# Decoder step on one core: the input stage's hook work reordered by query-key pairs, with a wide index rotation, grouped sample columns and strip scores

## The chip, the cores and the metric

One core of a Trainium2 chip runs the whole step in one launch. The metric is device time in microseconds, from the first to the last instruction of an execution; lower is better. Times of the trace are counted from the start of its span.

## What is computed

One step of a one-layer decoder for a prompt of 512 tokens and 8 sample sequences of one token each (width 1024, fp32), cut here to the part in question:

```python
z = rms_norm(x) @ w_in        # 31 column tiles: iq ik iw, aq ak av, mq mk mv mo
# group B, sparse attention: 4 heads x 128, index of 4 heads x 64
a_q, a_k = rope(rms_norm(aq)), rope(rms_norm(ak));  i_q, i_k = rope(iq), rope(ik)
score = einsum('bqh,bqhl->bql', iw, relu(einsum('bqhd,bld->bqhl', i_q, i_k)))
sel = top_k(score, 128 for the prompt, 256 for a sample over 1024 cached + 1 keys)
y_a = softmax(q . k[sel]) @ v[sel]     # cached k, v, index keys through a page table
# group A: mLSTM matrix memory, 4 heads x 128, chunks of 128
x = x + concat(y_m, y_a) @ w_out       # then cross-attention into 256 memory tokens, then a gated ConvFFN
```

The outputs are the two results and all new keys, values and states.

## The kernel before

**Stages.** The input stage multiplies 520 columns (512 prompt tokens and 8 samples, transposed) with 31 tiles of `w_in`. Then `pe_mixers`, `act_mixers` and `vec_mixers` finish attention, split its results, and run the mLSTM heads and the memory projections; output projection, cross-attention and FFN follow. Every engine has its own instruction stream, written out by hand; they meet at semaphores.

**A tile.** SP loads 512 KB of weights into one of two buffers (`raw`), ScalarE rounds them to the high part (`split_hi`, L2867), POOL subtracts to get the low part (L2829), TensorE runs 48 matmuls of 260 columns (`pe_product`, L240), and ScalarE copies the result out (L2902). `split_hi(n + 2)` is issued when tile n is done.

**Hooks.** After each quarter of a tile (12 matmuls) the three compute engines go through the same list `HOOKS[(tile, quarter)]` (`pe_hooks`, `act_hooks`, `vec_hooks`), each doing its part of a step. Quarter q of tile n is called quarter 4n + q below. ScalarE does the hooks of quarters 0 to 2 ahead of the next `split_hi` and those of quarter 3 behind it; what a hook waits for, everything behind it on its engine waits for. The steps are:
- `misc` turns the index tile to tokens; `vec_misc` rotates it tile by tile (L314 to L317, L554 to L559), and `act_gates` (L443) waits for its end. `idx_back` turns it back.
- `idx_score` and `idx_sel` score the keys for three of the prompt's query tiles and pick 128 each, in 16 rounds on VectorE (L587, L588), held as a mask in `selb`.
- `gather` fetches a quarter of the paged index keys (POOL, L812, at tiles 2, 8, 10, 12), transposes them (L378), scores them (L387) and leaves relu on ScalarE (L473). `sidx` puts the sample scores into rows; `rounds` picks 256 of them in 32 rounds of 8 (`vec_rounds`, L633 to L635).
- `turn` transposes a head of q, k or v to tokens (L409, the 8 sample columns by themselves L413); for q and k `act_head` norms it (L520 to L525), `rope` is `vec_head` (L714 to L717), `back` returns it (L421, L532). `head_s` and `back_s` do that for the samples (L687, L723, L724, L429).
- `att:i` is one of 18 pipelined steps of the prompt's attention over 16 (head, query tile) pairs: TensorE transposes the probabilities of pair i-1 (L956), scores pair i (L962) and multiplies pair i-2 with v (L970); VectorE scales pair i-1 (L999, L1000) and takes the maximum of pair i (L1008, L1010); ScalarE exponentiates (L986).
- `ml_prep` makes the mLSTM gates' sums (L1175, L1182).

In the input stage TensorE's side paths share four PSUM banks; `pe_bank` makes it wait until the last content of a bank has been read. Heads are turned from tile 12 on, all q before all k, and attention starts at quarter 82 (`if i == 0: pe.wait_ge(back_ready, 2 * H)`); 14 of its 18 steps lie in the input stage, the other four are the first work of the mixers, with the merge of the samples' selection (`vec_sidx_merge`, `vec_sidx_lookup`, L653 to L681) between them, before the memory tokens are transposed (`pe_mem_in`, L892), `pe_satt_rows` takes the found rows, and `pe_satt_k` (L1073) opens the loop over mLSTM heads.

## Time and profile before

| what | value |
|---|---|
| three runs | 1315.08, 1311.58, 1314.11 us; median 1314.11 |
| profiled execution | 1311.92 us, span 1310.2 us |
| TensorE | 1141.1 us busy (87%), 7911 matmul instructions, mean granted clock 0.909 |
| VectorE, ScalarE, POOL | 569.5, 498.8, 398.7 us busy |
| HBM | 111.81 MB read, 9.27 MB written |

The profile is of one execution. Busy time counts each engine by itself; an engine that is idle may wait for another or have nothing to do. PEclk is the share of TensorE's full clock that was granted: 1.00 is 2.4 GHz, 0.50 is 1.2 GHz, and what lies between is a mean over time at both. In lists of waits the instruction that waited stands left of the arrow and what released it on the right; in a timeline the idle time before a piece stands in brackets.

### The profile page before, as it was taken

The page shows a single profiled execution, that of the slowest core. Times are in us where ns is not written, and L with a number is a line of the kernel's source. Part 1 is how long each engine was busy: PE and PEld are TensorE (multiplying, and loading weights), DVE is VectorE, ACT ScalarE, POOL GpSimd, SP SyncE. Part 2 cuts the span into 40 slices and gives each one's busy share as a digit, 9 for nine tenths or more (in the row PEclk, how much of TensorE's full clock was granted, in tenths as well). Part 3 has the DMA queues.
Part 4 walks back from the last instruction along what each step waited for, and adds up shares of the span by engine and source line. Part 5 has one row for each costly group of instructions (what it writes and reads, how often), then busy time and mean ns, then how long its engine had stood idle before and what let it go on. Part 6 is the DMA issues. An engine that isn't in the chain of part 4 may idle for free.

```text
span 1310.2 us, 20055 instructions
## 1 busy us (share of the span) xinstructions
PE 1141.1 (87%) x7911; PEld 1002.7 (77%) x7911; DVE 569.5 (43%) x1069; ACT 498.8 (38%) x966; POOL 398.7 (30%) x200
## 2 busy tenths in 40 slices
PE   3878897877776896999978999969999999999997
PEld 3766887777763445778978976716999999998997
DVE  3326965865465676446232146351333434430000
ACT  5132336533234463243133543221455455443122
POOL 2221212222111212552322224510444444343442
PEclk9979779989896678897999999977999999999999
DMA  5221211231111214563451215660233323322332
GB/s 145 67 53 49 67 47 49 74 90 50 46 52 43 69 56 148 149 174 113 143 180 49 64 34 193 241 207 3 88 88 96 90 86 96 94 79 80 89 94 87
DMA packets 165332, 121.83 MB, mean 93 GB/s; under 512 B 7383, under 2 KB 154421, under 8 KB 164974
## 3 DMA queue, kind: packets, MB, share of 16 engines
q1 hardware_dynamic: 149536, 96.35, 24.7%
q10 hardware_dynamic: 12848, 14.08, 3.3%
q0 software_dynamic: 2880, 10.49, 3.0%
q8 instruction: 43, 0.70, 0.2%
q14 instruction: 25, 0.20, 0.1%
HBM read 111.81 MB, written 9.27 MB: 92 GB/s over the span
## 4 chain that ended last, share of the span: by engine, by line
PE 49%; issue 8%; DVE 6%; ACT 3%; DMA 3%; POOL 1%; ACTq 0%; SPq 0%; DVEq 0%; POOLq 0%
PE PS L240 32%; PE PS L1977 3%; PE PS L921 2%; DMA raw<-in_w_cv 1%; PE PS L2449 1%; PE PS L1937 1%; PE PS L1923 1%; POOL wlo L1685 1%; PE PS L1223 1%; PE PS L1906 1%; DMA out_s_c<-cb 1%; PE PS L1233 1%; DMA ckv<-in_cache_mem_v 1%; PE PS L1265 1%; PE PS L1235 1%
## 5 line engine op out<-in xcount | busy, mean ns | idle before, releaser
L1685 POOL TENSOR_TENSOR wlo<-raw,whi 128x1024 fp32r<-128x1024 f32 x84 | 201.1, 2395 | 393.1 <-ACT whi L840 393.1
L240 PE MATMUL PS<-ahi,whi 128*128 128x260 f32 (+1 forms) x1408 | 298.7, 294 | 15.5 <-POOL wlo L2829 9.9
L240 PE MATMUL PS<-alo,whi 128*128 128x260 f32 (+1 forms) x1408 | 290.1, 288 | 0.0
L240 PE MATMUL PS<-ahi,wlo 128*128 128x260 f32 (+1 forms) x1408 | 289.8, 288 | 0.0
L240 PEld LDWEIGHTS PS<-ahi,whi 128*128 128x128 f32 (+1 forms) x1408 | 225.0, 195 | 18.7 <-POOL wlo L2829 10.1
L840 ACT CAST whi<-raw 128x1024 fp32r<-128x1024 f32 x108 | 113.1, 1048 | 305.6 <-PE PS L240 254.7
L240 PEld LDWEIGHTS PS<-alo,whi 128*128 128x128 f32 (+1 forms) x1408 | 224.2, 194 | 0.0
L240 PEld LDWEIGHTS PS<-ahi,wlo 128*128 128x128 f32 (+1 forms) x1408 | 223.3, 194 | 0.0
L2829 POOL TENSOR_TENSOR wlo<-raw,whi 128x1024 fp32r<-128x1024 f32 (+1 forms) x31 | 73.4, 2369 | 283.0 <-ACT whi L2867 283.0
L2576 DVE SCALAR_TENSOR_TENSOR PS<-ub,cw,PS 128x512 f32<-128x512 f32 x44 | 33.2, 755 | 157.3 <-ACT PS L2554 157.3
L240 PE MATMUL PS<-gHi,whi 128*128 128x260 f32 x352 | 71.1, 283 | 0.0
L240 PE MATMUL PS<-gHi,wlo 128*128 128x260 f32 x352 | 70.8, 282 | 0.0
L240 PE MATMUL PS<-gLo,whi 128*128 128x260 f32 x352 | 70.7, 282 | 0.0
L854 POOL TENSOR_TENSOR wlo<-raw,whi 128x1024 fp32r<-128x1024 f32 x18 | 43.2, 2404 | 68.4 <-ACT whi L840 68.1
L2867 ACT CAST whi<-raw 128x1024 fp32r<-128x1024 f32 (+1 forms) x31 | 32.1, 1037 | 78.8 <-PE PS L240 78.5
L2668 DVE TENSOR_TENSOR xT<-xT,PS 128x520 f32 x8 | 5.6, 697 | 122.8 <-PE PS L240 122.8
L240 PEld LDWEIGHTS PS<-gLo,whi 128*128 128x128 f32 x352 | 54.3, 188 | 0.0
L240 PEld LDWEIGHTS PS<-gHi,whi 128*128 128x128 f32 x352 | 54.2, 188 | 0.1
L240 PEld LDWEIGHTS PS<-gHi,wlo 128*128 128x128 f32 x352 | 54.2, 188 | 0.0
L921 PE MATMUL PS<-hmhi,whi 128*128 128x256 f32 x128 | 41.6, 325 | 5.7 <-ACT mv_t L937 3.0
L921 PE MATMUL PS<-hmlo,whi 128*128 128x256 f32 x128 | 39.4, 308 | 0.0
L921 PE MATMUL PS<-hmhi,wlo 128*128 128x256 f32 x128 | 39.3, 307 | 0.0
(519 smaller groups left out, 1919.8 us busy)
## 6 DMA issues: line engine op xcount, KB each, us to landing
raw<-in_w_up SPq DMA_DIRECT2D x44, 512.0 KB, 3.8
raw<-in_w_in SPq DMA_DIRECT2D x30, 512.0 KB, 3.8
ckv<-in_cache_mem_v SPq DMA_DIRECT2D x8, 1024.0 KB, 5.5
raw<-in_w_down SPq DMA_DIRECT2D x16, 448.0 KB, 3.9
raw<-in_w_ck SPq DMA_DIRECT2D x8, 512.0 KB, 4.4
raw<-in_w_cv SPq DMA_DIRECT2D x8, 512.0 KB, 5.6
raw<-in_w_out SPq DMA_DIRECT2D x8, 512.0 KB, 4.1
ckv<-in_cache_mem_k ACTq DMA_DIRECT2D x4, 1024.0 KB, 8.2
```

The source lines that it names most:

```text
L240: ins = nc.tensor.matmul(out[0:m, half, 0:HALF], w[:, s, k, 0:m], x[:, k0 + k, half * HALF:(half + 1) * HALF], start=(first and k == 0 and ...
L840: nc.scalar.copy(whi[:, s], raw[:, s]).then_inc(hi_full[s], 1)
L854: nc.gpsimd.tensor_tensor(wlo[:, s], raw[:, s], whi[:, s].bitcast(F32), ALU.subtract).then_inc(split_full[s], 1)
L921: m = nc.tensor.matmul(PJ[1][:, s, 0:NMEM], w[:, s, k, :], x[:, k, :], start=(k == 0 and j == 0), stop=(k == KT - 1 and j == 2))
L1223: nc.tensor.matmul(pe_bank(pe, 2 + st % 2)[:, 0:n], z_m[:, H + h, st * P:(st + 1) * P], z_m[:, h, st * P:SEQ], start=True, stop=True).then ...
L1233: nc.tensor.matmul(nd[:, 0, s * P:SEQ], mv_tok[:, s, h * DH:(h + 1) * DH], dd[:, s % 2, 0:n], start=(s == 0), stop=(s == NTT - 1))
L1235: nc.tensor.matmul(nd[:, 1, s * P:SEQ], ones[:], dd[:, s % 2, 0:n], start=(s == 0), stop=(s == NTT - 1)).then_inc(nd_done, 1)
L1685: nc.gpsimd.tensor_tensor(wlo[:, s], raw[:, s], whi[:, s].bitcast(F32), ALU.subtract).then_inc(split_full[s], 1)
L1977: m = nc.tensor.matmul(PJ[o][:, half, 0:2 * P], w[:, k, o * P:(o + 1) * P], x[:, 4 * part + k, half * 2 * P:(half + 1) * 2 * P], start=(k ...
L2576: V(v.scalar_tensor_tensor(c, ub[:, s, r, 1:1 + SEQ], cw[:, 1, f:f + 1], c, ALU.mult, ALU.add))
L2829: g.tensor_tensor(wlo[:, s, :, 0:w], raw[:, s, :, 0:w], whi[:, s, :, 0:w].bitcast(F32), ALU.subtract).then_inc(split_full[s], 1)
L2867: a.copy(whi[:, s, :, 0:w], raw[:, s, :, 0:w]).then_inc(hi_full[s], 1)
```

## The change

The list of hooks is written anew, and some steps with it:
- Heads are turned in pairs (q0, k0, q1, k1, ...) from quarter 38; a head's `back` stands at least three quarters behind its `turn`. Attention waits only for its own pair, starts at quarter 57 (tile 14) and has all 18 steps, three quarters apart, in the input stage. `rt` holds q in one half and k in the other, so one semaphore replaces `rt_stored`'s two.
- `vec_misc` rotates the prompt's four token tiles in five wide operations instead of 24; `idx_back` moves from quarter 22 to 19, and the gates become a step of their own at quarter 22.
- `gather` transposes 128 columns at a time (two keys of a page); its scores become a step two quarters later, in which a sample takes a strip of 32 output partitions: 8 matmuls with the query (`iqS`, two keys' halves in 32 columns) standing and 128 columns moving. The weighting by head, before on VectorE, is done in `sidx` by eight matmuls with `wsel`, which `idx_back` makes from `lw` and `selB`. `vec_sample_sel` prepares these ahead of the tiles.
- The sample columns are turned by group of four heads (`samp`, one copy out) instead of with each head.
- `rounds` come singly, every second quarter from 56. `mem_sq` and `mem_scale` and the merge of the selection (`sidx_merge`, quarter 121) leave the mixers for the hooks; the squares are written to `tk` instead of PSUM. The mixers begin with `pe_mem_in`.

ScalarE's side of `gather`, `gscore`, `samp` and `sidx` follows TensorE's; POOL's gathers stay at tiles 2, 8, 10 and 12.

```diff
-        HOOKS = {(3, 1): ["misc"], (5, 2): ["idx_back"], (5, 3): ["idx_score:1"], (6, 0): ["gather:0"], (6, 3): ["idx_score:2"],
-                 (7, 1): ["idx_sel:1"], (8, 2): ["idx_score:3"], (8, 3): ["idx_sel:2"], (9, 0): ["gather:1"], (9, 1): ["idx_sel:3"], (9, 2): ["tables"],
-                 (11, 0): ["gather:2"], (13, 0): ["gather:3"], (14, 0): ["sidx"], (26, 0): ["ml_prep"],
-                 (19, 1): ["turn:mq0"], (20, 2): ["turn:mq1"], (21, 1): ["turn:mq2"], (21, 2): ["turn:mq3"]}
-
-        def at(n, q, step):
-            HOOKS.setdefault((n, q), []).append(step)
-
-        for g, first in (("aq", 12), ("ak", 16)):
+        HOOKS = {}
+
+        def at(quarter, *steps):
+            HOOKS.setdefault(divmod(quarter, 4), []).extend(steps)
+
+        at(13, "misc")
+        at(19, "idx_back")
+        at(21, "idx_score:1")
+        at(22, "gates")
+        at(23, "idx_score:2", "idx_sel:1")
+        at(31, "idx_score:3", "idx_sel:2")
+        at(36, "tables")
+        for c, quarter in enumerate((24, 33, 41, 49)):
+            at(quarter, f"gather:{c}")
+            at(quarter + 2, f"gscore:{c}")
+        for h, (turn, rope_q, back) in enumerate((((38, 42), (39, 43), (45, 47)), ((52, 55), (54, 56), (58, 61)),
+                                                  ((62, 65), (64, 67), (68, 71)), ((74, 77), (76, 79), (80, 83)))):
+            for g, name in enumerate(("aq", "ak")):
+                at(turn[g], f"turn:{name}{h}")
+                at(rope_q[g], f"rope:{name}{h}")
+                at(back[g], f"back:{name}{h}")
+        at(43, "idx_sel:3")
+        at(53, "sidx")
+        for g, quarters in (("av", (48, 59, 73, 86)), ("mk", (89, 94, 98, 103)), ("mv", (106, 109, 112, 116))):
             for h in range(H):
-                at(first + h, 0, f"turn:{g}{h}")
-                at(first + h, 2, f"rope:{g}{h}")
-                at(first + h + 1, 1, f"back:{g}{h}")
-            at(first + H - 1, 3, f"head_s:{g}")
-            at(first + H + (g == "ak"), 1, f"back_s:{g}")
-        for g, first in (("av", 17), ("mk", 21), ("mv", 25)):
-            for h in range(H):
-                at(first + h, 3, f"turn:{g}{h}")
-        ATT_FIRST = 14
-        for i in range(ATT_FIRST):
-            at((82 + 3 * i) // 4, (82 + 3 * i) % 4, f"att:{i}")
-        for n in range(14, 31):
-            at(n, 1, f"rounds:{1 if n < 16 else 2}")
+                at(quarters[h], f"turn:{g}{h}")
+        for g, quarter in (("aq", 55), ("ak", 70), ("av", 82), ("mq", 88), ("mk", 101)):
+            at(quarter, f"samp:{g}")
+        for g, quarter in (("aq", 85), ("ak", 92)):
+            at(quarter, f"head_s:{g}")
+            at(quarter + 6, f"back_s:{g}")
+        for i in range(H * NTT + 2):
+            at(57 + 3 * i, f"att:{i}")
+        for i in range(TOPK_S // 8):
+            at(56 + 2 * i, "rounds:1")
+        at(114, "ml_prep")
+        for i in range(2):
+            at(115 + 2 * i, f"mem_sq:{i}")
+            at(119 + i, f"mem_scale:{i}")
+        at(121, "sidx_merge")
...
         def pe_idx_back(pe):
 
-            pe.wait_ge(m_rot_ready, NTT + 1)
+            pe.wait_ge(m_rot_ready, 1)
             for f in range(3):
                 bank = pe_bank(pe, f % 2)
                 for tt in range(NTT):
                     m = nc.tensor.transpose(bank[:, tt * P:(tt + 1) * P], m_rot[:, tt, f * P:(f + 1) * P], ident[:])
                 m.then_inc(bank_full[f % 2], 1)
             bank = pe_bank(pe, 1)
-            for h in range(H):
-                m = nc.tensor.transpose(bank[0:D_IDX, h * B:(h + 1) * B], ms_rot[:, h * D_IDX:(h + 1) * D_IDX],
-                                        ident[0:B, 0:B])
+            pe.wait_ge(m_rot_ready, 2)
+            for t in range(H + 1):
+                m = nc.tensor.transpose(bank[:, t * B:(t + 1) * B], ms_rot[:, t * D_IDX:(t + 2) * D_IDX], ident[0:B, 0:B])
             m.then_inc(bank_full[1], 1)
+            pe.wait_ge(selB_ready, 1)
             pe.wait_ge(iwm_ready, 1)
-            m = nc.tensor.matmul(pe_bank(pe, 0)[:, 0:B * H], ones[0:B, :], tiny[0:B, 64:96], start=True, stop=True)
+            bank = pe_bank(pe, 0)
+            for r in range(2):
+                m = nc.tensor.matmul(bank[:, r * 64:(r + 1) * 64], lw[:, r].rearrange("b g x -> b (g x)"),
+                                     selB[:].rearrange("b g s c -> b (g s c)"), start=True, stop=True)
...
             pe.wait_ge(sg_full, 16 * (c + 1))
-            for g in range(4):
-                bank = pe_bank(pe, g % 2)
+            for g in range(2):
+                bank = pe_bank(pe, g)
                 for r in range(8):
-                    m = nc.tensor.transpose(bank[0:D_IDX, r * D_IDX:(r + 1) * D_IDX],
-                                            sg[:, (g * 8 + r) * D_IDX:(g * 8 + r + 1) * D_IDX], ident[0:B * NPG, 0:B * NPG])
-                m.then_inc(bank_full[g % 2], 1)
-            pe.wait_ge(ikc_full, 4 * (c + 1))
+                    m = nc.tensor.transpose(bank[:, r * B * NPG:(r + 1) * B * NPG], sg[:, (g * 8 + r) * P:(g * 8 + r + 1) * P],
+                                            ident[0:B * NPG, 0:B * NPG])
+                m.then_inc(bank_full[g], 1)
+
+        def pe_gather_score(pe, c):
+
+            pe.wait_ge(ikc_full, 2 * (c + 1))
+            bank = pe_bank(pe, 2)
+            for b in range(B):
+                r, g = 32 * (b % 4), b // 4
+                m = nc.tensor.matmul(bank[r:r + 32, g * P:(g + 1) * P], iqS[:, b, :], ikc[:, :, b * NPG:(b + 1) * NPG],
+                                     start=True, stop=True)
+            m.then_inc(bank_full[2], 1)
+
+        def pe_sidx(pe):
+
+            pe.wait_ge(rls_ready, 4)
...
-            for c in range(4):
-                m = nc.tensor.transpose(bank[0:2 * B, c * P:(c + 1) * P], s_sum[:, c].rearrange("p g b -> p (g b)"), ident[:])
+            for r in range(2):
+                for n, (g, s) in enumerate(((0, 0), (0, 1), (1, 0), (1, 1))):
+                    keys = rl_s[:, s].rearrange("p c (x q) -> p (c x) q", q=NPG)[:, :, 4 * g:4 * g + 4]
+                    m = nc.tensor.matmul(bank[0:2 * B, r * 256:(r + 1) * 256], wsel[:, r, g, s], keys,
+                                         start=(n == 0), stop=(n == 3))
...
-            if name[:2] != "mq":
-                bank = pe_bank(pe, 0)
-                for tt in range(NTT):
-                    m = nc.tensor.transpose(bank[:, tt * P:(tt + 1) * P], z[:, tt * P:(tt + 1) * P], ident[:])
-                m.then_inc(bank_full[0], 1)
-            if name[:2] != "mv":
-                i = 0 if name[:2] == "mk" else 1
-                nc.tensor.transpose(pe_bank(pe, i)[0:B, 0:P], z[:, SEQ:T], ident[:]).then_inc(bank_full[i], 1)
+            bank = pe_bank(pe, 0)
+            for tt in range(NTT):
+                m = nc.tensor.transpose(bank[:, tt * P:(tt + 1) * P], z[:, tt * P:(tt + 1) * P], ident[:])
+            m.then_inc(bank_full[0], 1)
...
+        def pe_samp(pe, g):
+
+            bank = pe_bank(pe, 0)
+            for h in range(H):
+                tile_ready(pe, f"{g}{h}")
+                n = TI[f"{g}{h}"]
+                z = z_a[:, n - 3] if n < 15 else z_m[:, n - 15]
+                m = nc.tensor.transpose(bank[0:B, h * DH:(h + 1) * DH], z[:, SEQ:T], ident[:])
+            m.then_inc(bank_full[0], 1)
...
+            j = 2 * h + g
...
-            for tt in range(NTT + 1):
-                prompt = tt < NTT
-                x, rot, w = (m_tok[:, tt], m_rot[:, tt], P) if prompt else (ms_tok[:], ms_rot[:], B)
-                tab = rope_i[:, tt] if prompt else rope_is[:]
-                cos, sin = (tab[:, a].unsqueeze(1).to_broadcast([w, 5, D_IDX // 2]) for a in range(2))
-                V(rope(halves(x[:, 0:ROT], 5), halves(m_tmp[0:w, 0], 5), halves(m_tmp[0:w, 1], 5),
-                       halves(rot[:, 0:ROT], 5), cos, sin))
-                V(v.tensor_copy(rot[:, ROT:ROT + D_IDX], rot[:, H * D_IDX:ROT]), m_rot_ready)
-                if prompt:
-                    V(v.tensor_copy(iw_tok[:, tt], x[:, ROT:ROT + H]))
-                V(v.tensor_tensor(gt[0:w, tt], x[:, ROT + H:N_MISC], bif[0:w], ALU.add))
+            h2 = D_IDX // 2
+            cos, sin = (rope_i[:, :, a].unsqueeze(2) for a in range(2))
+            V(v.tensor_tensor(m_rot[:, :, 0:ROT].rearrange("p t (g d) -> p t g d", d=h2),
+                              m_tok[:, :, 0:ROT].rearrange("p t (g d) -> p t g d", d=h2),
+                              cos.to_broadcast([P, NTT, 10, h2]), ALU.mult))
+            x, t, r = (y.rearrange("p t (h a d) -> p t h a d", h=5, a=2) for y in (m_tok[:, :, 0:ROT], m_tmp[:], m_rot[:, :, 0:ROT]))
+            for a in range(2):
+                V(v.tensor_tensor(t[:, :, :, a], x[:, :, :, 1 - a], sin.to_broadcast([P, NTT, 5, h2]), ALU.mult))
+            for a, op in enumerate((ALU.subtract, ALU.add)):
+                V(v.tensor_tensor(r[:, :, :, a], r[:, :, :, a], t[:, :, :, a], op))
+            V(v.tensor_copy(m_rot[:, :, ROT:ROT + D_IDX], m_rot[:, :, H * D_IDX:ROT]), m_rot_ready)
...
-                if i == 0:
-                    pe.wait_ge(back_ready, 2 * H)
+                if qt == 0:
+                    pe.wait_ge(back_ready, 2 * h + 2)
...
         def pe_mixers(pe):
-            for i in range(ATT_FIRST, N_ATT + 2):
-                pe_att(pe, i)
-                if i == ATT_FIRST:
-                    pe_sidx_merge(pe)
...
         def act_mixers(act):
-            for i in range(ATT_FIRST, N_ATT + 2):
-                act_att(act, i)
-                n = i - ATT_FIRST
-                if n < 2:
-                    act_mem_square(act, n)
-                elif n < 4:
-                    act_mem_scale(act, n - 2)
...
         def vec_mixers(dve):
-            vec_sidx_halves(dve)
-            for i in range(ATT_FIRST, N_ATT + 2):
-                vec_att(dve, i)
-                if i == ATT_FIRST:
-                    vec_sidx_merge(dve)
-                elif i == ATT_FIRST + 1:
-                    vec_sidx_lookup(dve, 1, 4)
-                elif i == ATT_FIRST + 2:
-                    vec_sidx_lookup(dve, 4, NPG)
```

## Rows read from the trace of the kernel before

**Rows 1.** Windows of L240 alone: stretch, length, busy times, PEclk, DMA share, GB/s.
```profile
50.97:59.86 8.89, 8.89 (x72) 8.68 (x72) 1.00 0.20 57
98.50:102.70 4.20, 4.20 (x19) 4.20 (x20) 0.50 0.02 4
51.00:208.00 157.00, 76.23 (x528) 73.56 (x528) 0.78 0.19 49
```

**Rows 2.** Windows of all engines: PE, PEld, DVE, ACT, POOL busy, PEclk, DMA.
```profile
59.86:69.74 9.88, 0.00 (x0) 0.00 (x0) 8.58 (x26) 3.50 (x6) 2.40 (x2) 0.62 0.00 0
86.42:98.50 12.08, 9.52 (x65) 8.95 (x65) 0.89 (x3) 4.10 (x5) 0.00 (x0) 0.63 0.16 43
347.14:389.80 42.66, 37.26 (x277) 35.59 (x277) 23.85 (x64) 14.12 (x30) 7.27 (x3) 0.94 0.20 62
389.80:421.00 31.20, 15.18 (x52) 10.76 (x52) 17.13 (x47) 14.38 (x26) 4.72 (x2) 0.62 0.11 34
```

**Rows 3.** Waits from 60 to 372: total us, times, longest.
```profile
ACT tiny L443 <- DVE tiny L563: 13.9, 1, 13.9
...
PE PS L421 <- ACT rw L525: 8.3, 6, 1.7
```

**Rows 4.** Timeline of VectorE at the start of the index rotation.
```profile
51.76 0.32 DVE L314 TENSOR_TENSOR m_tmp<-m_tok,rope_i 128x160 f32<-128x160 f32 x1 [19.42 <-ACTq L438]
```

**Rows 5.** Timeline from 182: a POOL subtraction beside VectorE.
```profile
182.02 2.35 POOL L2829 TENSOR_TENSOR wlo<-raw,whi 128x1024 fp32r<-128x1024 f32 x1 [3.94 <-ACT whi L2867]
182.08 2.85 DVE L714 TENSOR_TENSOR rw<-rw,rope_g 128x512 f32<-128x512 f32 x1
...
184.96 0.69 DVE L716 TENSOR_TENSOR rw<-rw,rope_g 128x512 f32<-128x512 f32 x1
```

**Rows 6.** Groups of TensorE, 48 to 421: busy, mean ns, idle before.
```profile
L387 PE MATMUL PS<-iqS,ikc 64*128 64x4 f32 x128 | 27.9, 352 | 5.6 <-ACTq L472 5.6
...
L378 PE MATMUL PS<-ident,sg 64*64 64x64 f32 x128 | 11.1, 239 | 8.7 <-ACT ikc L470 5.6 <-ACT tk L464 2.9
```

**Rows 7.** Timeline of TensorE, an attention step at 380.
```profile
379.61 0.65 PE L956 MATMUL PS<-ident,aw 128*128 128x128 f32 x4 [1.62 <-DVE aw L1000]
...
380.33 0.83 PE L970 MATMUL PS<-aw,av_tok 128*128 128x128 f32 x6
```

**Rows 8.** The tile sg: its four gathers, issue to landing.
```profile
DMA to landing us min/median/max: 5.1/5.8/6.6
```

**Rows 9.** Timeline of VectorE: first selection round, and the tables after the last.
```profile
111.32 0.43 DVE L587 MAX8 tiny<-tk 128x8 f32<-128x256 f32 x1
...
178.40 0.89 DVE L700 TENSOR_TENSOR rope_g<-rope_m,qg 128x256 f32<-128x256 f32 x2
```

**Rows 10.** Timeline of VectorE: maximum of a step, and two rounds.
```profile
373.39 0.69 DVE L1008 CUSTOM_DVE_ANT_0 aw<-PS,selb 128x512 f32<-128x512 f32 x1 [2.24 <-PE PS L962]
...
374.31 0.68 DVE L633 MAX8 svals<-srow 16x8 f32<-16x513 f32 x1
...
376.59 0.68 DVE L633 MAX8 svals<-srow 16x8 f32<-16x513 f32 x1
```

**Rows 11.** Timeline of VectorE: from the start of `head_s` to the next round.
```profile
220.07 0.68 DVE L723 TENSOR_TENSOR hs_tmp<-sw 8x512 f32<-8x512 f32 x1
...
228.97 0.68 DVE L633 MAX8 svals<-srow 16x8 f32<-16x513 f32 x1
```

**Rows 12.** Timeline of TensorE: `ml_prep`, and the first sample key row.
```profile
334.16 0.28 PE L1175 MATMUL PS<-gt,tri 128*128 128x4 f32 x2
...
338.35 0.72 PE L1182 MATMUL PS<-ident,ab 128*4 128x128 f32 x4 [0.72 <-ACT rows L1187]
...
428.52 2.07 PE L1073 MATMUL PS<-sw,rowsel 8*128 8x512 f32 x2 [2.91 <-DVE hmlo L907]
```

**Rows 13.** Timeline of VectorE: first and last operation of merge and lookup.
```profile
398.86 0.68 DVE L653 COPY srow<-PS 8x512 f32<-8x512 f32 x1 [1.92 <-PE PS L641]
...
414.89 0.28 DVE L681 COPY rowf<-srow 8x256 f32<-8x256 f32 x1
```

170 lines of the change are left out of this document (95 added, 75 removed).

## The prediction

> **What bounds the kernel now.** I read the windows by stage first. The input stage (tiles 0 to 30) and the attention and selection steps behind it run until 421 of 1310.2 us; everything later is untouched, so only that part can pay. TensorE is the engine that sets its length, but not by its products: in 157 us from 51 to 208 the products (L240) are busy for 76.2 us [rows 1], while a quarter of a tile, 12 matmuls, takes 8.89/6 = 1.48 us where the clock is full (2.4 GHz) and 19 matmuls take 4.2 us where it is at half [rows 1]. The rest is hook work between the quarters, waits, and half clock. The engine windows show two such places: 9.9 us with no matmul at all, and a gather step of 12.1 us at a mean clock of 0.63; and the tail from 389.8 to 421.0, where TensorE is busy 15.2 of 31.2 us [rows 2]. The waits name the releasers [rows 3]: ScalarE stood 13.9 us for VectorE's index rotation before it split the next weight; `pe_back` waits 8.3 us in 6 goes, 1.4 each, for the head that ScalarE is still reading out of the same bank.
>
> **The change, part by part.** The unit is the quarter at full clock, 1.45 us (between 1.40 and 1.48). First stretch: quarters 14 to 57 (from 51.0, before at about 207.6: tile 14's second quarter).
> - *Gates moved from 13 to 22, wide rotation.* The split of tile 5 no longer stands behind the rotation: the 9.9 us without a matmul [rows 2] go. What is late next is `idx_back`, moved up from quarter 22 to 19, which is reached at 59.9. The rotation starts at 51.8 [rows 4]. A multiply over 160 elements takes 0.32 us [rows 4], one over 512 takes 0.69 [rows 5], so some 1.05 ns an element and 0.15 of start: one pass over 1280 is 1.5 us, four over 640 are 0.83 each, with copies 5.3 us: ready at 57, the sample rows at 59.5. That fits, but only just. What could spoil it is in [rows 5]: a VectorE multiply that started 0.06 us behind POOL's subtraction took 2.85 us instead of 0.69. One such block makes the rotation ready at 59.2, two would cost TensorE 1.6 us. The Trainium skill (SBUF — State Buffer, section on the two separate sides) says the port pair is an exclusive lock: the later one, if both inputs lie in SBUF, waits for the whole of POOL's instruction. By that rule five wide passes could each be hit, and the sum would lose up to 9 us; the trace agrees on the length of one block (2.35 us of POOL), but POOL runs one such subtraction a tile, so at most two fall in. The sum takes none.
> - *Gathers.* Four gathers cost TensorE 11.1 + 8.7 us (transposes, and idle before them) and 27.9 + 5.6 us (the 64x4 scores) [rows 6]: 53.3. Afterwards 16 transposes instead of 32, 1.1 us a gather (11.1/8 is 1.4, at a clock that was partly half), without a wait between (each bank once), and, two quarters later, 8 matmuls of 128 columns. The near rows are the attention's 128-column products, 0.2 us each (6 instructions, two to a product, in 0.83 us with their tail [rows 7]); the far end is the old 0.44 us each. 8 x 0.2 = 1.6 us. Four times 2.7 is 10.8: saved 42.5 (35 by the far end). The gather's transfer lands 5.8 us after its issue [rows 8]; POOL issues it behind the split of tiles 8, 10, 12, some 4.5 us (ScalarE's rounding, the subtraction of 2.35 [rows 5], its issue) after quarter 27, 35 or 43, so it lands by about 10.3 us; the nearest user is quarter 41, six quarters, a `gscore` and a turn (10.9 us) after 35: hidden, with nothing to spare.
> - *Half clock.* 528 products in 76.2 us against 528 x 0.121 = 63.9: 12.3 us, which I count as gone with the idle places that the half-clock stretches followed.
> - *Against that:* `sidx` becomes eight 256-column products, at twice the 0.2 us 3.4 us with its tail, for 0.6 before; it and `samp:aq` (same quarter as `turn:ak1`) meet bank 0 while a head is read out. ScalarE needs 1.45 + 1.4 = 2.9 us for that [rows 3], so 1.5 and 3.3 us. Two more turns and backs, 1.3. `back:aq0` at 45 waits for VectorE, 3.5. Together 12.6.
> Sum 9.9 + 42.5 + 12.3 - 12.6 = 52 us: quarter 57 is over at 155.5. VectorE has its own floor there: from the first selection to the tables it needs 178.4 - 111.3 = 67.1 us [rows 9] without a wait, tables and three ropes 10.3 more; starting at 76 it has `rope:aq1` done at 153.4, just ahead of `back:aq1`. Here it becomes the bound, beside TensorE.
>
> Second stretch: attention steps 0 to 17 at quarters 57 to 108, one each three quarters. Neither engine can run ahead: TensorE's transposes need `att_p` of VectorE's step, VectorE's maximum needs the score issued behind them. So each interval is the longer of two sums. TensorE: three quarters 4.35, the step 1.3 (379.61 to 381.16, less 0.25 of tail that overlaps what follows [rows 7]), a turn or back 0.6: 6.5. VectorE: a round of `vec_rounds` is 376.59 - 374.31 = 2.28 us [rows 10]; a step is 1.5 us waiting for TensorE (2.24 in [rows 10], of which 0.7 was a busy bank), 0.9 from the maximum to the next round [rows 10], 0.7 scaling (an estimate from the same size of row): 3.1. Rounds come every second quarter, so intervals hold one (5.4) and two (7.7) in turn.
> - seven with one round: TensorE's 6.5, 45.5; two with one round in which a head was turned one quarter ahead of the step (65, 77), so that bank 0 is busy for 1.3 more, 7.8: 15.6.
> - two with two rounds 7.7, two with a turned head and another turn or back (62, 74) 8.5: 32.4; two with a rope (three passes of 0.69 and their gaps, 2.2 [rows 5]) 9.9: 19.8.
> - two with `head_s`: 228.97 - 220.07 = 8.9 us [rows 11] on VectorE: 16.6 each, 33.2. Before it stood where TensorE did not wait for attention; now it stands between steps.
> Sum 146.5, and 4 for half clock after the two long waits: step 17 at 306. Quarters 109 to 118 with three turns and `ml_prep` (4.9: 334.16 to 339.07 [rows 12]) 21.2; 119 to 121 4.4: 332. The merge matmul 0.9 (an estimate: two passes of 512 columns, twice a 260-column product's 0.12 each, and the way to VectorE). Then VectorE's merge and lookup, 398.86 to 415.2 [rows 13] less the 5 us in which it served or awaited attention: 11.3, rows found at 344. TensorE meanwhile ends tile 30 and the memory transposes (7.7 us) and waits 4 us. From `satt_rows` to L1073, 0.5 + 7.0 us, nothing changes: 351.7, before 428.5 [rows 12]. `mem_square` and the scale are hidden beside tiles 28 to 30; if memory lands late ScalarE stands some 4 us, with no split behind it, so nothing. The attention tail is thus not free of cost: it is in the intervals above.
>
> **Sum:** 428.5 - 351.7 = 77 us, of the profiled execution's 1311.9 (span 1310.2) leaves 1235; the median of the runs is 2.2 above it, so **1236 us**.
>
> **Rivals.**
> - *Full overlap, 0.17.* The lock-step costs nothing and VectorE alone sets the second stretch: 32 rounds 73.0, 16 steps 49.6, five ropes 11, two `head_s` 18, `ml_prep` 5.2, merge 11.6, the merge matmul and the way to L1073 8.9: 177.3 from 153.4, so 330.7 instead of 351.7: 1215. For it: that is within 10% of the 196 us of the interval sum. Against: the one-round intervals are TensorE's.
> - *Tight lock-step and half clock left, 0.20.* The half clock comes back at the share of the old early stretch (mean 0.78, so 44% of the time [rows 1]): 44 quarters x 0.44 x 1.16 us = 22 us (12 matmuls at half are 2.65, at full 1.48), or each of 17 intervals loses 1.3 to a blocked scaling [rows 5]. 1258.
> - *Slower, 0.03.* TensorE waits a little for VectorE at every step, and the clock stays at half through the whole stage: 110 quarters x 1.16 = 128 us more than forecast, 1364. It decides once 77/128 = 60% of the quarters run at half. For it: every stretch with a low clock in [rows 2] follows or holds a wait. The Trainium skill (TensorE: Matmul & The Clock Gate, section "What's actually happening") says that the throttled state is the default and activity releases it; by that rule a stage full of short waits could be this case. Against: 347 to 390, with its waits for attention, keeps a mean of 0.94 [rows 2]. Work hidden behind VectorE makes the price smaller, so 1364 is its upper end.
> - *Nothing comes through, 0.02.* VectorE is late by so much that `rows_found` stands where it did; 1314. Against: its whole busy time after quarter 57 is 177 us of 220.
>
> **How the numbers follow.** Forecast 0.58, with its own bounds 1222 to 1250 (gather products at the far end +8, a blocked rotation +2, one-round intervals at VectorE's 5.4 -8). The two neighbours stretch it to 1210 to 1262, which leaves out the 0.05 of the far cases and some 0.07 of each neighbour's own spread. A measurement of this kernel tells about 0.3%, 4 us, from no change. Faster 0.95, same 0.02, slower 0.03, which are the cases above.
>
> **What would show it.** No wait of L240 for POOL near 60; gathers near 1.1 us and their scores near 1.6; the end of tile 14 near 156 instead of 208; attention steps 6.5 and 7.7 us apart in turn, two near 16; VectorE busy over 80% from 90 to 345; mean clock of 50 to 300 near 0.95; the L1073 product first at 350. Wrong would be: steps evenly 9 us or more apart, a clock near 0.8, TensorE waiting for POOL's split because ScalarE stands in a hook, or a gap before the mixers of over 10 us.

## The result, and the profile after

Four executions of each kernel were timed.

| | before | after | forecast |
|---|---|---|---|
| median (lowest to highest), us | 1313.28 (1311.58 to 1315.08) | 1249.57 (1247.38 to 1251.62) | 1236 (1210 to 1262) |
| ratio, 95% interval | | 0.9514 [0.9491, 0.9538] | 0.941 |
| profiled execution's span, us | 1310.2 | 1245.6 | 1233.4 |
| mean granted clock | 0.909 | 0.931 | |

The time falls by 63.7 us; 77 were forecast. Five points on the way show where the forecast and the run part. "End" is the span; the last column but one is the start of TensorE's first sample key row (L1073 before, L1140 after), behind which the code is the same in both kernels. The execution profiled is the fastest of the four of the kernel after, 2.2 us below their median.

| us from the start | step 0 of attention | step 17 | row numbers found | first sample key row | end |
|---|---|---|---|---|---|
| forecast | 155.5 | 306 | 344 | 351.7 | 1233.4 |
| after | 165.5 | 319.6 | 364.2 | 372.0 | 1245.6 |
| late by | 10.0 | 13.6 | 20.2 | 20.3 | 12.2 |

So 10.0 us are lost before attention starts, 3.6 in it, 2.5 from step 17 to the merge matmul (347.7 against 306 + 21.2 + 4.4 = 331.6), 4.1 from there to the row numbers, and 8.1 come back behind the first key row.

**First stretch.** Windows of L243 alone in the kernel after (length, busy PE and PEld, PEclk, DMA share, GB/s), the answer to the third line of [rows 1]:

```profile
49.40:167.30 117.90, 77.71 (x540) 73.44 (x540) 0.91 0.27 71
```

540 products at 0.121 us would be 65.3 us. The difference is 12.4 us, as many as the 12.3 of before, which the sum had counted as half clock and as gone. It isn't all half clock. The same windows, cut to single pieces of products between two hooks:

```profile
102.50:105.70 3.20, 3.14 (x24) 2.93 (x24) 1.00 0.02 5
119.10:120.85 1.75, 1.68 (x12) 1.50 (x12) 1.00 1.02 289
64.40:70.00 5.60, 5.45 (x24) 5.25 (x24) 0.53 0.26 66
129.80:135.10 5.30, 5.21 (x24) 5.05 (x24) 0.56 0.26 54
```

At full clock a piece of 12 is busy for 1.68 us and not for 12 x 0.121 = 1.45, one of 24 for 3.14: each piece pays some 0.23 at its ends, and the 22 pieces of this stretch some 5.0. Half clock falls on four pieces of 24 (from 64.4, 96.7, 129.8 and 161.0: 5.45, 4.66, 5.21 and 4.66), 7.4 us over 3.14 each. Before, with 13 pieces, the same split leaves some 9 us. So of the half clock under the products only some 2 us went. That on the other work and on idle time went for the most part: a mean clock of 0.78 over the 157 us of before is 69 us at half clock, one of 0.91 over 117.9 is 21 us.

The gathers came out better than forecast. Groups of TensorE from 49 to 375, of the kernel after, against [rows 6]:

```profile
L402 PE MATMUL PS<-ident,sg 64*128 64x64 f32 x64 | 4.8, 225 | 0.6 <-DMA sg<-in_cache_idx_k,pidx 0.6
L423 PE MATMUL PS<-rl_s,wsel 128*16 128x256 f32 x16 | 3.6, 379 | 1.7 <-ACT rw L565 1.7
L412 PE MATMUL PS<-ikc,iqS 128*32 128x128 f32 x64 | 2.6, 279 | 0.0
```

53.3 us became 4.8 + 0.6 + 2.6 = 8.0: a gather's transposes take 1.2 and its scores 0.65 (1.1 and 1.6 forecast). The transfer was late once, by 0.6.

At tile 5 no product waits for POOL any more, but `idx_back`, reached at 58.2, does. Timeline of VectorE and then of POOL, kernel after, at the rotation:

```profile
50.33 1.49 DVE L590 TENSOR_TENSOR m_rot<-m_tok,rope_i 128x1280 f32<-128x1280 f32 x1 [17.70 <-ACTq L472]
51.86 1.69 DVE L595 TENSOR_TENSOR m_tmp<-m_tok,rope_i 128x640 f32<-128x640 f32 x2
53.58 3.75 DVE L597 TENSOR_TENSOR m_rot<-m_rot,m_tmp 128x640 f32<-128x640 f32 x2
57.36 0.29 DVE L598 COPY m_rot<-m_rot 128x256 f32<-128x256 f32 x1
...
59.64 2.48 DVE L337 TENSOR_TENSOR ms_rot<-m_tmp 8x160 f32<-8x160 f32 x1
```

```profile
53.85 2.80 POOL L2875 TENSOR_TENSOR wlo<-raw,whi 128x1024 fp32r<-128x1024 f32 x1 [5.80 <-ACT whi L2913]
59.60 2.34 POOL L2875 TENSOR_TENSOR wlo<-raw,whi 128x1024 fp32r<-128x1024 f32 x1 [2.96 <-ACT whi L2913]
```

The two passes over 640 elements at 51.86 took 1.69 together, the same pair at 53.58, the second of which met POOL's subtraction, 3.75; a pass over 160 elements that began 0.04 us behind POOL took 2.48 instead of 0.31, ending 0.18 behind POOL. The prompt's part was ready at 57.6 (forecast 57 to 59.2), the sample rows only at 62.3 (forecast 59.5). Timeline of TensorE, same place:

```profile
58.20 1.03 PE L373 MATMUL PS<-ident,m_rot 128*128 128x128 f32 x8
60.56 0.65 PE L373 MATMUL PS<-ident,m_rot 128*128 128x128 f32 x4 [1.32 <-ACT iqT L483]
62.48 0.44 PE L378 MATMUL PS<-ident,ms_rot 8*128 8x8 f32 x5 [1.27 <-DVE ms_rot L603]
63.46 1.08 PE L384 MATMUL PS<-selB,lw 8*128 8x64 f32 x4 [0.54 <-issue]
```

3.1 us of small waits, where the sum had none; half clock follows them.

**Attention.** Waits of TensorE from 49 to 375, kernel after (total us, times, longest), the answer to the second line of [rows 3]:

```profile
PE PS L1023 <- DVE aw L1067: 33.4, 7, 9.3
PE PS L1090 <- DVE rowf L730: 9.6, 1, 9.6
PE PS L455 <- DVE rt L766: 4.6, 1, 4.6
PE PS L446 <- ACT rw L565: 4.1, 1, 4.1
```

L1023 is the transpose of the probabilities that VectorE has scaled (L1067): the lock-step that was forecast. Timeline of TensorE at steps 2, 3, 4, 11 and 13:

```profile
179.11 0.41 PE L1023 MATMUL PS<-ident,aw 128*128 128x128 f32 x2 [1.69 <-ACT rw L565]
...
187.66 0.55 PE L1023 MATMUL PS<-ident,aw 128*128 128x128 f32 x3 [2.53 <-DVE aw L1067]
...
199.63 1.11 PE L1023 MATMUL PS<-ident,aw 128*128 128x128 f32 x4 [5.38 <-DVE aw L1067]
...
260.89 0.69 PE L1023 MATMUL PS<-ident,aw 128*128 128x128 f32 x2 [8.59 <-DVE aw L1067]
...
284.80 1.12 PE L1023 MATMUL PS<-ident,aw 128*128 128x128 f32 x4 [9.33 <-DVE aw L1067]
```

The intervals were 6.0, 7.6, 8.6, 12.0, 8.6, 8.5, 8.6, 12.1, 8.5, 15.0, 7.9, 16.0, 7.7, 7.6, 5.9, 7.7 and 5.9: 154.1 us. The two of 12 hold a rope and two rounds (9.9 forecast, one of the rope's passes taking 2.71 at 192.4 beside POOL's subtraction), the 15.0 and 16.0 `head_s` (16.6 forecast). POOL's subtraction is met more often than that once: passes of 0.69 us last 2.14 at 181.08, 2.71 at 192.41, 2.13 at 218.76, 2.79 at 231.54 and 2.71 at 273.51, and one of 0.41 lasts 2.46 at 254.17. Together that is 11.1 us, and all six lie on the critical chain of this stretch. The sum had no term for them. Windows of all engines, kernel after (PE, PEld, DVE, ACT, POOL busy, PEclk, DMA), against [rows 2]:

```profile
166.00:250.00 84.00, 65.04 (x481) 61.49 (x480) 57.22 (x131) 38.43 (x111) 16.66 (x7) 0.94 0.19 53
250.00:306.00 56.00, 37.26 (x273) 34.88 (x272) 38.25 (x87) 16.75 (x36) 9.51 (x4) 0.85 0.18 54
306.00:350.00 44.00, 41.53 (x317) 38.82 (x315) 24.74 (x57) 18.10 (x29) 9.58 (x4) 0.92 0.26 79
350.00:372.00 22.00, 11.30 (x45) 6.16 (x43) 20.01 (x45) 9.06 (x17) 9.21 (x6) 0.72 0.31 88
```

Neither engine is full in the first two lines: each waits for the other in turn. VectorE was to be busy over 80% from 90 to 345 and is busy for 188.0 of those 255 us, 74%; the mean clock from 50 to 300 is 0.90, where 0.95 was expected.

**Merge and lookup.** Timeline of VectorE, kernel after, against [rows 13]:

```profile
348.87 0.68 DVE L702 COPY srow<-PS 8x512 f32<-8x512 f32 x1 [5.67 <-PE PS L690]
...
353.71 2.35 DVE L725 TENSOR_SCALAR srow<-rowf,tiny 8x256 f32<-8x256 f32 x1
356.09 2.32 DVE L727 TENSOR_SCALAR srow<-rowf,tiny 8x256 f32<-8x256 f32 x1
...
358.89 0.34 DVE L727 TENSOR_SCALAR srow<-rowf,tiny 8x256 f32<-8x256 f32 x1
```

The same instruction takes 0.34 us by itself and 2.35 and 2.32 while POOL runs two subtractions for the memory weights (353.54 to 358.26). That is 4.0 of the 4.1 us of this stretch, and it is part of the 9.6 us that TensorE waits for the rows. Where the merge falls at another time the blocks can be missed. VectorE's same chain in e9, from its first operation to its last:

```profile
306.66 0.68 DVE L702 COPY srow<-PS 8x512 f32<-8x512 f32 x1 [6.72 <-PE PS L690]
...
317.63 0.28 DVE L730 COPY rowf<-srow 8x256 f32<-8x256 f32 x1
```

It takes 11.3 us there, the figure of the forecast, with no operation stretched, against 15.2 in the kernel after. The Trainium skill ("SBUF — State Buffer", section "Who interferes with whom") counts the copy and the tensor-scalar form among the operations that can take the port pair shared with GpSimd, beside those with two SBUF inputs. The trace agrees: this one has a single wide input. The prediction had weighed that lock at the rotation and, in a rival, at the scaling, and had no term for it here.

**Behind it.** From the first key row to the end the kernel before took 881.7 us and the one after 873.6. The code is the same; see e7. Some 1 us of the 8.1 can be the choice of execution: the one profiled before lies 1.4 us below its median, the one after 2.2.

### The profile page after: what moved, and what is told of

Read it like the earlier page. It is cut to its first block, busy times and chain, and to the rows that moved or that the text cites. A ratio compares the mean times of both kernels' runs of the same rounds, so it can differ in the third digit from the quotient of the medians.

```text
span 1245.6 us, 19773 instructions
## 1 busy us (share of the span) xinstructions
PE 1100.2 (88%) x7798; PEld 964.9 (77%) x7798; DVE 571.0 (46%) x1048; ACT 485.3 (39%) x943; POOL 399.4 (32%) x200
## 4 chain that ended last, share of the span: by engine, by line
PE 65%; DVE 16%; issue 9%; ACT 6%; DMA 2%; POOL 2%; ACTq 1%; DVEq 0%; POOLq 0%; SPq 0%
PE PS L243 42%; PE PS L2023 3%; PE PS L988 3%; DVE tk L647 1%; PE PS L2495 1%; DVE tiny L646 1%; PE PS L1983 1%; PE PS L1969 1%; PE PS L1458 1%; POOL wlo L1731 1%; PE PS L1289 1%; PE PS L1952 1%; PE PS L1029 1%; DVE sidx L683 1%; DMA ckv<-in_cache_mem_v 1%
## 5 line engine op out<-in xcount | busy, mean ns | idle before, releaser
L243 PE MATMUL PS<-ahi,whi 128*128 128x260 f32 (+1 forms) x1408 | 298.4, 294 | 5.6 <-POOL wlo L1731 3.6
L243 PE MATMUL PS<-alo,whi 128*128 128x260 f32 (+1 forms) x1408 | 288.4, 287 | 0.0
L243 PE MATMUL PS<-ahi,wlo 128*128 128x260 f32 (+1 forms) x1408 | 288.2, 287 | 0.0
L243 PEld LDWEIGHTS PS<-ahi,whi 128*128 128x128 f32 (+1 forms) x1408 | 223.4, 194 | 10.2 <-issue 9.2
L243 PEld LDWEIGHTS PS<-alo,whi 128*128 128x128 f32 (+1 forms) x1408 | 222.5, 193 | 0.0
L243 PEld LDWEIGHTS PS<-ahi,wlo 128*128 128x128 f32 (+1 forms) x1408 | 221.8, 192 | 0.0
L243 PE MATMUL PS<-gHi,whi 128*128 128x260 f32 x352 | 71.1, 283 | 0.0
L243 PE MATMUL PS<-gHi,wlo 128*128 128x260 f32 x352 | 70.8, 282 | 0.0
L243 PE MATMUL PS<-gLo,whi 128*128 128x260 f32 x352 | 70.7, 282 | 0.0
L921 POOL TENSOR_TENSOR wlo<-raw,whi 128x1024 fp32r<-128x1024 f32 x18 | 43.2, 2404 | 58.1 <-ACT whi L907 57.7
L243 PEld LDWEIGHTS PS<-gLo,whi 128*128 128x128 f32 x352 | 54.3, 188 | 0.0
L243 PEld LDWEIGHTS PS<-gHi,whi 128*128 128x128 f32 x352 | 54.2, 188 | 0.1
L243 PEld LDWEIGHTS PS<-gHi,wlo 128*128 128x128 f32 x352 | 54.2, 188 | 0.0
L1023 PE MATMUL PS<-ident,aw 128*128 128x128 f32 x40 | 9.1, 337 | 38.0 <-DVE aw L1067 33.4
```

What stands on the lines that cost most here:

```text
L243: ins = nc.tensor.matmul(out[0:m, half, 0:HALF], w[:, s, k, 0:m], x[:, k0 + k, half * HALF:(half + 1) * HALF], start=(first and k == 0 and ...
L921: nc.gpsimd.tensor_tensor(wlo[:, s], raw[:, s], whi[:, s].bitcast(F32), ALU.subtract).then_inc(split_full[s], 1)
```

## The experiments

All are edits of the kernel after but e11. "Key row" is again the start of the first sample key row.

| run | median us | ratio to before [95%] | step 0 | step 17 | key row | key row to end |
|---|---|---|---|---|---|---|
| before | 1313 | | | | 428.5 | 881.7 |
| after | 1249.57 | 0.9514 [0.9491, 0.9538] | 165.5 | 319.6 | 372.0 | 873.6 |
| e1 gates back | 1251.42 | 0.954 [0.95, 0.9581] | 165.6 | 322.0 | 374.5 | 875.3 |
| e2 old gathers | 1292.73 | 0.9844 [0.9802, 0.9887] | 207.5 | 364.3 | 416.8 | 875.7 |
| e3 late attention | 1248.92 | 0.9515 [0.9475, 0.9554] | 208.0 | 353.6 | 365.4 | 882.8 |
| e4 round inside | 1235.77 | 0.9427 [0.9387, 0.9467] | 165.9 | 304.4 | 355.8 | 874.7 |
| e5 filled waits | 1245.36 | 0.9491 [0.9475, 0.9507] | 159.2 | 316.1 | 368.6 | 871.4 |
| e6 waits moved | 1246.26 | 0.9492 [0.9463, 0.9521] | 150.8 | 318.1 | 370.5 | 873.7 |
| e7 merge earlier | 1250.89 | 0.9517 [0.9497, 0.9538] | 166.4 | 322.5 | 369.3 | 882.8 |
| e8 narrow rotation | 1256.59 | 0.9577 [0.9546, 0.9609] | 170.4 | 327.0 | 379.5 | 875.0 |
| e9 moved, rounds inside | 1227.12 | 0.9353 [0.9325, 0.9381] | 147.5 | 296.5 | 348.8 | 876.5 |
| e10 filled, rounds inside | 1227.56 | 0.9359 [0.9321, 0.9396] | 160.0 | 300.6 | 353.1 | 873.7 |
| e11 gates alone (on before) | 1308.91 | 0.9974 [0.9957, 0.9991] | | | 426.1 | 883.4 |
| e12 all, filled | 1219.56 | 0.9286 [0.9257, 0.9315] | 155.8 | 299.2 | 344.7 | 878.3 |

**e1, the gates back at quarter 13.**

```diff
-        at(22, "gates")
+        at(13, "gates")
```

> The changed kernel, with the gates' exponential and logarithm back at quarter 13, behind the index rotation. Theory A (the split of tile 5 stood behind that wait on ScalarE): the rotation now ends near 60 instead of 65, so TensorE stands some 4 to 6 us with no product after idx_back, where the old kernel stood 9.9; 1250 becomes 1254 to 1256. Rival B (the wide rotation alone had already removed the wait, moving the gates did nothing): within 1 us of 1250.

1.9 us more, and the intervals of the two ratios overlap. The waits at `idx_back` only changed shape. Timeline of TensorE in e1:

```profile
62.74 1.11 PE L373 MATMUL PS<-ident,m_rot 128*128 128x128 f32 x4 [3.63 <-ACT iqT L483]
```

3.63 us in one piece for ScalarE, against 1.32 + 1.27 + 0.54. With the wide rotation and `idx_back` where they are, the place of the gates is worth next to nothing.

**e11, the gates moved in the kernel before, and nothing else.**

```diff
-        HOOKS = {(3, 1): ["misc"], (5, 2): ["idx_back"], (5, 3): ["idx_score:1"], (6, 0): ["gather:0"], (6, 3): ["idx_score:2"],
+        HOOKS = {(3, 1): ["misc"], (5, 2): ["gates", "idx_back"], (5, 3): ["idx_score:1"], (6, 0): ["gather:0"], (6, 3): ["idx_score:2"],
...
+                elif what == "gates":
+                    vec_gates(dve)
```

> The kernel before with one part of the change alone: the gates at quarter 22 instead of 13, so that VectorE's index rotation does not stand between ScalarE and its split of the next weight. Theory A: the 9.9 us in which TensorE had no matmul near 60 go, and nothing waits in their place, since idx_back at 22 needs the rotation only later: 1303 to 1306 against 1313. Rival B: the wait moves to idx_back at 22, or to ScalarE's copies there, as it did in the changed kernel with the gates put back, where the move was worth 1.9 us: 1309 to 1313.

4.3 us, between both. The wait of 9.9 for POOL is gone, and over half of it is back at once. Timeline of TensorE in e11:

```profile
68.08 2.96 PE L353 MATMUL PS<-ident,m_rot 128*128 128x128 f32 x12 [5.26 <-DVE ms_rot L556]
```

So the 9.9 us were for the most part the price of a rotation that is late, whoever waits for it; the move by itself has 4.3 of them.

**e8, the rotation tile by tile again**, at its new place.

```diff
-                              cos.to_broadcast([P, NTT, 10, h2]), ALU.mult))
...
+            for tt in range(NTT):
+                cos, sin = (rope_i[:, tt, a].unsqueeze(1).to_broadcast([P, 5, h2]) for a in range(2))
+                V(rope(halves(m_tok[:, tt, 0:ROT], 5), halves(m_tmp[:, 0], 5), halves(m_tmp[:, 1], 5),
+                       halves(m_rot[:, tt, 0:ROT], 5), cos, sin))
```

> The changed kernel with the index rotation done tile by tile again (four times as many instructions of a quarter of the width), at its new place at quarter 13. The wide rotation had its input from 50.3 to 57.6 with one block by POOL in it. Before, the same narrow rotation took VectorE from 51.8 past 62. Theory A: its instructions pay their start of some 0.15 us four times, so VectorE has it ready 3 to 6 us later than the wide one, TensorE's idx_back at 58 waits 3 to 6 us longer, and the total is 2 to 6 us more. Rival B: VectorE catches up, ScalarE was late for idx_back anyway (wait of 1.3 for iqT), so the total is within 2 us of 1250.

7.0 us more, a little above theory A's end. Waits of TensorE in e8:

```profile
PE PS L373 <- DVE m_rot L593: 6.3, 1, 6.3
```

The narrow passes last 0.33 us for 160 elements, 2.6 us for 1280; the wide one takes 1.49. POOL's subtraction stretched one of them and one copy (2.40 and 2.24 us). The narrow rotation meets two blocks in the prompt's part and the wide one only one, so up to 2 us of the 7.0 are that and not the width. e1 and e8 are measured in the same surroundings: the rotation's width carries most of the gain at this place, and the gates' move next to none of it.

**e2, the old gathers**: transposes of 64 columns, 64x4 scores, weighting on VectorE and the old `sidx`.

```diff
-            at(quarter + 2, f"gscore:{c}")
...
-            for g in range(2):
+            for g in range(4):
...
+            for b in range(B):
+                for pg in range(2):
+                    j = (pg * B + b) * H
+                    p0 = b * NPG + 4 * pg
+                    m = nc.tensor.matmul(bank[:, j:j + H], ikc[:, p0:p0 + 4, :].rearrange("d a r -> d (a r)"),
+                                         iqS[:, :, b], start=True, stop=True)
```

> The changed kernel, with the old gather: 32 transposes of 64 columns, scores as 64x4 products, head weights on VectorE, sidx by transposes. Theory A (the gather's work on TensorE was worth 40 to 45 us, and sidx gives back 3): 1285 to 1292, the four gathers at 11 to 13 us each. Rival B (VectorE is the bound of the first stretch from 76 on, so most of what the gathers save would be waited away): under 1270, with the wait for the first head's rotation gone instead.

43.2 us more, two thirds of the whole change. Groups of TensorE from 48 to 300 in e2:

```profile
L409 PE MATMUL PS<-iqS,ikc 64*128 64x4 f32 x128 | 27.3, 347 | 6.2 <-ACTq L510 6.2
L400 PE MATMUL PS<-ident,sg 64*64 64x64 f32 x128 | 10.5, 234 | 7.9 <-ACT ikc L508 4.3 <-DMA sg<-in_cache_idx_k,pidx 3.6
L428 PE MATMUL PS<-ident,s_sum 128*16 128x128 f32 x4 | 0.6, 271 | 1.7 <-ACT rw L569 1.7
```

27.3 + 6.2 + 10.5 + 7.9 = 51.9 against 8.0, less the 3 us by which the new `sidx` is longer: 40.9, and step 0 moves by 42.0. All of it arrives at the end (key row +44.9). The 64x4 scores ran at half clock (0.50 over 7.0 us from 85.7), the strips at full clock, so not all of this is the shape.

**e3, attention from quarter 82 again**, four steps at the head of each of the three mixers.

```diff
-        for i in range(H * NTT + 2):
-            at(57 + 3 * i, f"att:{i}")
+        for i in range(14):
+            at(82 + 3 * i, f"att:{i}")
...
+            for i in range(14, N_ATT + 2):
+                pe_att(pe, i)
```

> The changed kernel, with attention steps 0 to 13 at quarters 82 to 121 and 14 to 17 at the head of the mixers, all else in place. Theory A (a step costs the longer of two sums wherever it stands; early steps only fill quarters 57 to 81 and the tail has no products to hide its four steps): 10 to 20 us slower, 1260 to 1270. Rival B (moving attention forward is what gained most of the 64 us): 1290 or more. Rival C (placement is neutral, VectorE's total decides): within 5 us of 1250.

Nothing lost. TensorE gets to quarter 82 at 208, some 30 us earlier than with eight steps done on the way, and gives it back at the steps behind: its waits for VectorE at them sum to the same (34.4 us, longest 12.9). So attention's early start is worth nothing in the total: rival C. The key row is even 6.6 us earlier, and what follows 9.2 us longer (more on that in e7).

**e4, one round inside each of the steps 1 to 15**, between scaling and maximum, where VectorE waited for TensorE.

```diff
-        for i in range(TOPK_S // 8):
-            at(56 + 2 * i, "rounds:1")
+        for quarter in [56] + list(range(58, 106, 3)):
+            at(quarter, "rounds:1")
...
+                if i in range(1, 16):
+                    vec_rounds(dve, 1)
```

> The changed kernel, with one round of the selection moved inside each attention step 1 to 15, between the scaling that releases TensorE and the maximum that waits for TensorE; the other 17 rounds at quarter 56 and every third from 58 to 103. Theory A (lock-step: VectorE idles 1.7 to 4.4 us at each step for TensorE, and two-round intervals set the pace): plain intervals fall to 6.5 us, steps 0 to 17 take 154 - 15 = 139 us, and 1250 becomes 1230 to 1238. Rival B (TensorE's own pace and the busy bank set the intervals): no more than 3 us faster. Rival C (the maximum is now late, exponential and scaling with it, and TensorE waits longer): slower.

13.8 us less; steps 0 to 17 take 138.5 us instead of 154.1. Waits of TensorE from 49 to 375 in e4:

```profile
PE PS L1023 <- DVE aw L1067: 19.6, 7, 7.0
PE PS L1092 <- DVE rowf L730: 9.6, 1, 9.6
```

19.6 us of waiting instead of 33.4, the difference being the gain. The other side is VectorE's wait for the scores. Waits of VectorE from 165, first in the kernel after, then in e4:

```profile
DVE aw L1075 <- PE PS L1029: 31.3, 14, 3.6
```

```profile
DVE aw L1077 <- PE PS L1029: 1.5, 2, 0.8
```

This shows the lock-step at work: VectorE stood 2.2 us at each of 14 steps because nothing stood in its queue that could be done then. (In e4 another 10.4 us ahead of L1077, in 5 pieces, have no releaser in the trace.)

**e5, the idle places of the first stretch filled** with products whose result is not used.

```diff
+        def pe_fill(pe, n):
+            pe.wait_ge(bank_read[3], 1)
+            for _ in range(n):
+                nc.tensor.matmul(BANKS[3][:, 0:HALF], ahi[:, 0, 0:P], ahi[:, 0, 0:HALF], start=True, stop=True)
```

> The changed kernel with idle places of the first stretch filled: 9 products of 128x260 whose result nobody reads ahead of the second and the third bank of idx_back, 12 ahead of sidx, 30 ahead of samp:aq, 34 ahead of back:aq0; nothing is left out. In the changed kernel the 540 products of L243 between 49.4 and 167.3 us were busy 77.7 us, against 540 x 0.121 = 65.3 at full clock: 12.4 us of half clock that I had counted as gone. Theory A: the idle places just ahead of the half-clock stretches are what brings them. Then, with TensorE busy there, the mean clock of that stretch goes from 0.91 to 0.95 or more, the products are busy 66 to 71 us, and the first attention step starts 4 to 9 us earlier than 165.5; the total 4 to 9 us less, about 1243. Rival B: the half-clock stretches come from something else than these waits (they come anyway, at other places): clock 0.90 to 0.92, products still 76 to 79 us, total within 3 us of 1250 or a few us above it, because a filler runs past the end of the wait that it covers.

Windows of L243 alone in e5:

```profile
49.40:161.00 111.60, 71.17 (x540) 66.76 (x540) 0.98 0.29 75
```

The same 540 products in 71.2 us instead of 77.7, step 0 6.3 us earlier: theory A. Less the 5.0 us of the pieces' ends, under 1 us of half clock is left of the 7.4. So the half clock of this stretch does follow the idle places, though none is longer than 4.6 us, where the kernel before had one of 9.9 and, around its four gathers, 14.3 in all. Place and half clock don't go one to one: the wait of 1.15 us ahead of the scores at 94.97 is there in e5 too, not filled, and the 24 products behind it now run at full clock. 3.4 of the 6.3 are left at the key row, because the second step then waits 1.62 us for VectorE, and the third and later ones as before.

**e6, five hooks moved behind what they wait for.**

```diff
-        at(19, "idx_back")
-        at(21, "idx_score:1")
+        at(20, "idx_back")
+        at(22, "idx_score:1")
...
-        for h, (turn, rope_q, back) in enumerate((((38, 42), (39, 43), (45, 47)), ((52, 55), (54, 56), (58, 61)),
+        for h, (turn, rope_q, back) in enumerate((((38, 42), (39, 43), (47, 50)), ((52, 55), (54, 56), (58, 61)),
...
-        at(53, "sidx")
+        at(54, "sidx")
...
-        for g, quarter in (("aq", 55), ("ak", 70), ("av", 82), ("mq", 88), ("mk", 101)):
+        for g, quarter in (("aq", 79), ("ak", 70), ("av", 82), ("mq", 88), ("mk", 101)):
```

> The changed kernel with five hooks moved to where their operand is ready: idx_back 20 for 19 and idx_score:1 22 for 21, the two backs of the first pair 47 and 50 for 45 and 47, sidx 54 for 53, samp:aq 79 for 55. The waits at these places in the changed kernel were 1.32 + 1.27 + 0.54, 4.64, 1.70 and 4.05: 13.5 us. Theory A: each was a wait for work that would have been ready a few quarters later, so 8 to 12 us of them go, the first attention step starts 8 to 12 us earlier than 165.5, and the total is 4 to 12 us less (1238 to 1246), less than the whole if VectorE, which gets no faster, then makes TensorE wait at an attention step. Rival B: VectorE bounds the first stretch too (its floor was 153.4 for the last head of the second pair), so the waits only change place: first attention step within 3 us of 165.5, total within 3 us of 1250.

Step 0 is issued 14.7 us earlier, and then almost all of it is given back. Timeline of TensorE in e6:

```profile
158.82 1.11 PE L455 MATMUL PS<-ident,rt 128*128 128x128 f32 x4 [6.16 <-DVE rt L766]
...
165.15 1.09 PE L436 MATMUL PS<-ident,z_a 128*128 128x128 f32 x4 [2.62 <-ACT z_a L571]
```

6.2 us for the rope of `aq1`, 2.6 behind it, and the next 24 products at half clock; the second step comes 2.7 us earlier than in the kernel after, and the total is 3.3 us less. Neither forecast holds for both numbers: the first step came earlier than either had it, and the total gained a little less than theory A's least. Rival B's reason is the better one: VectorE, busy 62.8 of the 66 us from 100 to 166 here, bounds the end of this stretch. Its floor of 153.4 in the prediction was 5 us too low (158.8).

**e7, the last rounds packed and the merge four quarters earlier.**

```diff
-            at(56 + 2 * i, "rounds:1")
+            at(56 + 2 * i if i < 26 else 82 + i, "rounds:1")
...
-        at(121, "sidx_merge")
+        at(117, "sidx_merge")
```

> The changed kernel with the last six sample rounds one each quarter (108 to 113) instead of every second, and the merge at quarter 117 instead of 121. In the changed kernel TensorE waited 9.6 us for the row numbers (364.2, L1090) and VectorE stood idle 5.7 us just before the merge. Theory A: the merge is late only by its place in the order, so the wait of 9.6 goes down to 0 to 4 and the total by 6 to 9 us, to 1241 to 1244. Rival B: VectorE is the bound until there; the rounds, packed, make TensorE wait at attention steps 17 and behind by what the end gains: total within 3 us of 1250.

Waits of TensorE from 340 to 375 in e7:

```profile
PE PS L1090 <- DVE rowf L730: 4.0, 1, 4.0
PE PS L1140 <- DVE hmlo L974: 1.3, 1, 1.3
```

The wait for the rows fell by 5.6 us as theory A has it, and from step 17 to the key row there are 46.7 us instead of 52.4; the total did not move. 3.0 us had been lost by step 17, and what follows the key row takes 882.8 instead of 873.6. In the 300 us behind it the waits for `mv_t`, for VectorE at L1299 (`DVEq`) and for `hsq` are together 3.7 us longer; the 1.3 for `hmlo` lie ahead of the row. e3, where TensorE reaches the rows without a wait, shows the same 882.8, and so did the kernel before (881.7); the eight kernels with the full wait of 9.6 (after, e1, e2, e4, e5, e6, e8, e10) lie between 871.4 and 875.7. But each of these is one execution, e7's the slowest of its four and that of the kernel after the fastest. If executions of a kernel differ only behind the key row, which no run shows, the median ones would take 879.9 in e7 and 881.8 in e3 against 875.8 in the kernel after, and up to 878.2 with the full wait (e4). That leaves some 2 to 6 us of the 9.2. So part of the 9.6 us was probably no loss: other engines could get ahead with the memory tiles and the mixers. That is argued from these waits and not shown by a run that changes them alone.

**e9, e6 and e4 together**, without a round inside the steps with `head_s` behind them, the merge at 113.

```diff
-        at(121, "sidx_merge")
+        at(113, "sidx_merge")
...
+                if i in range(1, 16) if i not in (10, 12) else ():
+                    vec_rounds(dve, 1)
```

> The changed kernel with the five hooks moved as in the run before (e6), one sample round inside the attention steps 1 to 15 except the two with head_s behind them (10 and 12), and the merge at quarter 113 instead of 121. The round inside the steps alone gave 13.8 us, the moved hooks alone 3.3, because VectorE, which then bounded, kept most of it (first attention step reached 14.7 us earlier, the second only 2.7). Theory A: the two add up or do better, since the rounds inside the steps unload VectorE, and the earlier merge takes the wait of 9.6 us down by 3 or more: 1222 to 1232, row numbers found at 330 to 340. Rival B: VectorE is still the bound up to the first attention step (its selection rounds and ropes end there at about 153), so the moved hooks bring nothing more, and what the merge gains comes back downstream, where the two runs with an early merge took 882.8 us from L1140 to the end and the others 871 to 875: 1233 to 1240.

1227.1, in theory A's range. Waits of TensorE from 49 to 375 in e9:

```profile
PE PS L1023 <- DVE aw L1067: 16.2, 6, 4.9
PE PS L455 <- DVE rt L766: 8.4, 2, 6.4
PE PS L1251 <- DVE ab L1263: 8.1, 1, 8.1
PE PS L1142 <- DVE hmlo L974: 5.2, 1, 5.2
```

The merge at 113 now stands on VectorE ahead of `ml_prep` (8.1), and the row numbers are there so early that TensorE waits at the first key row for `hmlo`, the low part of the memory tokens, which VectorE makes (5.2).

**e10, e4 with the fillers of e5.** The edit is the sum of both.

> The kernel with the round inside the attention steps (e4, 1235.8) and, on top, the filler products of e5 in the idle places of the first stretch. In e5 the 540 products were busy 71.2 us instead of 77.7 and the first attention step came 6.3 us earlier, but only 3.4 of it were left at L1140, since VectorE then made TensorE wait at the second step. Theory A: the clock gain does not depend on the attention; first step near 159.5, total 3 to 7 us below 1235.8: 1229 to 1233. Rival B: VectorE, with one round more per step from the start, takes it all: total within 2 us of 1235.8.

The medians are 8.2 us apart, the profiled executions 3.7 (spans 1226.8 and 1230.5): the fillers' gain is there with attention's rounds moved too, as theory A has it, with a size between 4 and 8 (its range was 3 to 7). Step 0 comes 5.9 us earlier than in e4 and the key row 2.7, so VectorE takes back about half here too, as in e5.

**e12, e9 with the merge at 117 and fillers ahead of `back:aq0` (14) and `back:aq1` (50).**

```diff
-        at(113, "sidx_merge")
+        at(117, "sidx_merge")
...
+            if j in (0, 2):
+                pe_fill(pe, 14 if j == 0 else 50)
```

> The kernel of e9 (1227.1) with the merge at quarter 117 instead of 113, and filler products in its two waits for VectorE's rope: 14 ahead of back:aq0 and 50 ahead of back:aq1, whose result nobody reads. In e9 TensorE waited 6.4 us ahead of back:aq1 and ran its next 24 products at half clock (mean clock 0.91 from 100 to 166), then 8.1 us at ml_prep, for VectorE, because the merge at 113 stood ahead of it there. Theory A: the fillers bring 3 us by the clock, and the merge behind ml_prep turns 8.1 us of wait into one of 3 to 6 at the row numbers: 1219 to 1225. Rival B: VectorE bounds the head of the attention and takes the 3 us, and what the merge gains is waited for at the rows instead: within 2.5 us of 1227.

1219.6, 30 us below the kernel after and 93.5 below the one before; no run was faster. Waits of TensorE from 49 to 375 in e12:

```profile
PE PS L1030 <- DVE aw L1074: 16.7, 7, 4.9
PE PS L1099 <- DVE rowf L737: 4.0, 1, 4.0
PE PS L462 <- DVE rt L773: 4.0, 1, 4.0
```

The wait of 8.1 is gone, and one of 4.0 at the rows stands in its place; the mean clock from 100 to 166 is 0.95 instead of 0.91. The two edits came in one run, so their shares are not told apart. The profile is of the slowest of the four executions, 1224.75 us.

## Why the prediction was right, and where its terms were off

The mechanism held: TensorE's hook work was the price, the gathers its largest part, and attention then ran in lock-step with VectorE. The miss of 13.6 us is 12.2 in the span and 1.4 in that the profiled execution was faster than the median by more than was assumed. The 12.2 are 20.3 us lost up to the first key row, in the sizes of the terms below, less 8.1 that came back behind it for a reason that the prediction did not have. That part of its closeness is luck.

- **Half clock, 12.3 us counted as gone: nothing of it went from the products' busy time** (12.4 left). This is the mis-sized term of the first stretch and the largest of all. It had two faults. Some 3 us of the 12.3 were no half clock but the ends of pieces, and with 22 pieces for 13 these grew to 5.0. And of the half clock, some 9 us, 7.4 stayed: the reason given was right (e5: fill the idle places, and 6.5 go), the inference was not, since most idle places were made shorter and not removed.
- **Gates and the split, 9.9 forecast.** Alone 4.3 (e11), within the change 1.9 (e1). The step "the sum takes none" for `idx_back` and for POOL's blocks was wrong by 3.1 us of waits; the second block, held possible, came. The wide rotation carries 7.0 with one block less (e8), where the prediction had it only as a condition of the move.
- **Gathers, 42.5 forecast: 45.3 in the groups** (53.3 to 8.0), and 43.2 in the time with the longer `sidx` charged (e2). The strip product costs 0.08 us at full clock, not the 0.2 of the attention's row.
- **Against that, 12.6.** `sidx` 3.6 + 1.7 (3.4 + 1.5), `samp:aq` 4.05 (3.3), `back:aq0` 4.64 (3.5), a late transfer 0.6: 2.9 more. Clock, waits and gathers make 12.3 + 3.1 + 2.9 - 2.8 = 15.5 against the 10.0 by which step 0 was late. Of the 5.5 us in the other direction 1.5 lie ahead of the stretch, whose first product started at 49.5 and not at 51.0; the rest was not traced.
- **Lock-step, 146.5 + 4: 154.1.** Sorted by length, the list forecast and the one measured differ by at most 2.2 us at any place (9.9 for 12.1), but in order of time the 6.5 and 7.7 in turn are there only at the start and the end, and the mean interval is 9.1. The 11.1 us of passes stretched by POOL had no term, and intervals that were shorter than forecast (5.9 for 6.5, 15.0 and 16.0 for 16.6) hid a part of them. Rival "full overlap" is refuted by 33.4 us of waits; e4 shows that 13.8 of them could be had back by the order of VectorE's queue.
- **Merge and lookup, 12.2 for matmul and VectorE: 16.4.** 4.0 of the 4.2 us are two instructions blocked by POOL. Run at another time (e9), the chain takes the 11.3 us forecast; in e7 and e12 it meets two blocks again.
- **What follows, 0: 8.1 us less.** The prediction held that nothing changes behind `satt_rows`. That the longer wait there gave other engines a lead fits e7 and e3 and is not shown by itself.
- **Attention's early start** had no term of its own, and e3 shows it is worth nothing by itself. Its place matters through the waits that it brings to TensorE, not through its start.
- **Two sums of the prediction are off by their own terms.** The terms set against the gains add up to 12.4 and not 12.6, and TensorE's for a one-round interval, 4.35 + 1.3 + 0.6, to 6.25 and not 6.5 (measured 5.9 and 6.0). Neither changes the forecast by more than 2 us.
- The slower rival needed 60% of the quarters at half clock. The mean clock from 166 to 306 was 0.94 and 0.85, with a wait at nearly every step. The Trainium skill ("TensorE: Matmul & The Clock Gate", section "What's actually happening") has the throttled state as the default that activity releases; the trace agrees in direction (0.72 in the last 22 us, where TensorE is half idle), and waits of 1.69, 2.53 and 5.38 us at steps 2 to 4 did not hold the clock down (0.94 from 166 to 250).

## What to carry to other kernels

Price half clock per idle place, not per microsecond of idleness: behind the wait of 9.9 us in the kernel before, 36 products took 7.32 us where 36 take 4.57 at full clock, 2.8 more, and four places after, with waits of 1.2 to 4.6 us, cost 1.5 to 2.3 each, while other short waits cost nothing. Making waits shorter gave little of it back here, covering them did. Where two engines hand a tile back and forth, look for work that can stand between the two halves of the slower one's step (a round moved by a few lines was worth 13.8 us), and move a hook only after asking which engine's total bounds the stretch: 14.7 us of earlier issue came out as 2.7. And a wait at the end of a stage may be paying for the next stage's start, so measure the total and not the wait.

## What the runs showed of the hardware

- VectorE waits out POOL's subtraction (2.35 us) with small instructions too: 8x160 elements took 2.48 us instead of 0.31, a copy of 128x64 2.24 instead of 0.20, a tensor-scalar over 8x256 2.35 instead of 0.34. Not every one is held: a tensor-scalar over 128x1 took its usual 0.15 at 218.58, inside POOL's subtraction of 217.95 to 220.35. The maximum that reads PSUM was not held either: at 217.97 in the kernel after it took 0.56 us, 0.02 behind POOL's start, while the rope pass behind it took 2.13 instead of 0.69.
- An fp32 product with 32 output partitions and 128 columns costs 0.08 us (8 in 0.65); one of before, with 4 columns moving and 128 columns of keys standing, 0.44 (64 in 27.9). The first ran at full clock and the second at half (0.50 from 91.6 to 98.5), so shape and clock share the difference; the few moving columns saved nothing. The weight load of one is 330 ns in the median there and 110 ns for the 32 standing columns of the strip.
